# Attention scores of two head pairs issued as one TensorE operation, with a new order table, in an eight-core encoder layer

**Profiler page.** One profiled execution on the slowest core, in us unless ns is written; L12 is line 12 of the kernel. 1 busy time (PEld: TensorE's weight loads), 2 busy tenths in 40 slices (PEclk: granted clock), 3 DMA queues, 4 the chain that ended last, 5 costly groups with the idle time before them and its releaser, 6 DMA issues.

```text
span 780.8 us, 12135 instructions; the slowest of 8 cores (773.8 to 780.8 us)
## 1 busy us (share of the span) xinstructions
PE 735.8 (94%) x5079; PEld 369.5 (47%) x5079; DVE 539.2 (69%) x759; ACT 408.3 (52%) x610; POOL 57.6 (7%) x107
## 2 busy tenths in 40 slices
PE   0389999999999999999999999999999999999996
PEld 0244445665545654544444444444444544444444
DVE  2360337699898975798898989989898844444444
ACT  1633769687699896845454454544545411111113
POOL 0001100110000000110111110111111100000000
PEclk9999999999999999999999999999999999999999
DMA  8889876579505759443433334343345553333222
GB/s 207 264 246 173 226 232 136 97 134 227 174 28 186 212 159 256 103 62 53 67 55 57 57 49 68 55 66 55 43 67 54 101 75 135 112 113 119 89 107 81
DMA packets 38758, 93.71 MB, mean 120 GB/s; under 512 B 11824, under 2 KB 12208, under 8 KB 37680
## 3 DMA queue, kind: packets, MB, share of 16 engines
q0 software_dynamic: 22000, 30.02, 26.5%
q1 hardware_dynamic: 16560, 62.65, 24.2%
q10 hardware_dynamic: 144, 0.26, 0.1%
HBM read 106.16 MB, written 16.78 MB: 157 GB/s over the span
## 4 chain that ended last, share of the span: by engine, by line
PE 85%; DMA 10%; DVE 3%; ACT 1%; issue 0%; SPq 0%; DVEq 0%
PE ps L756 83%; DMA mst<-w_ada 4%; DMA xs<-x 2%; PE ps L761 2%; DMA win<-w_in 2%; DMA xr<-x 2%; DMA xs<-w_out 1%; DVE wo L793 0%; DVE xr L787 0%; DVE fy L787 0%; ACT jd L781 0%; ACT xn L781 0%; DVE yfb L850 0%; ACT yfb L781 0%; ACT pT L781 0%
## 5 line engine op out<-in xcount | busy, mean ns | idle before, releaser
L756 PE MATMUL ps<-hT,wup 128*128 128x512 bf16 x1408 | 304.5, 379 | 0.0
L756 PEld LDWEIGHTS ps<-hT,wup 128*128 128x128 bf16 x1408 | 137.6, 98 | 165.2
L756 PE MATMUL ps<-wd,aT 128*128 128x512 bf16 (+1 forms) x726 | 152.3, 373 | 0.0
L793 DVE SCALAR_TENSOR_TENSOR accv<-ps,colp_s,accv 128x1023 f32<-128x1023 f32 (+1 forms) x88 | 112.6, 1279 | 33.0 <-ACT accv L781 32.2
L793 DVE SCALAR_TENSOR_TENSOR accg<-ps,colp_s,accg 128x1023 f32<-128x1023 f32 (+1 forms) x88 | 112.6, 1279 | 3.5 <-ACT accg L781 2.0
L756 PEld LDWEIGHTS ps<-wd,aT 128*128 128x128 bf16 x726 | 71.0, 98 | 80.7
L781 ACT ACTIVATE accg<-ps,colp_s 128x1024 f32<-128x1024 f32 x44 | 53.0, 1205 | 93.4 <-PE ps L756 93.4
L756 PE MATMUL ps<-hT,win 128*128 128x512 bf16 x384 | 91.9, 389 | 3.6 <-DVE hT L830 2.2
L781 ACT ACTIVATE jd<-xd 128x1024 bf16<-128x1024 f32 (+2 forms) x18 | 17.3, 960 | 127.5 <-DVE xd L787 127.5
L781 ACT ACTIVATE sgm<-accg 128x1024 bf16<-128x1024 f32 x44 | 46.5, 1057 | 44.9 <-DVE accg L793 44.8
L781 ACT ACTIVATE pT<-ps 128x1024 bf16<-128x1024 f32 x64 | 63.7, 1020 | 5.7 <-PE ps L756 5.6
(11 more groups left out here) (131 smaller groups left out, 715.7 us busy)
## 6 DMA issues: line engine op xcount, KB each, us to landing
wup<-w_up POOLq DMA_DIRECT2D x44, 256.0 KB, 4.0
mst<-w_ada SPq DMA_DIRECT2D x8, 1024.0 KB, 7.2
xs<-x SPq DMA_DIRECT2D x16, 512.0 KB, 7.1
xr<-x SPq DMA_DIRECT2D x16, 512.0 KB, 5.3
x2s<-xr SPq DMA_DIRECT2D x16, 512.0 KB, 3.2
xd<-x2s SPq DMA_DIRECT2D x16, 512.0 KB, 3.3
y<-xd SPq DMA_DIRECT2D x15, 512.0 KB, 2.6
stb<-w_ada POOLq DMA_DIRECT2D x12, 512.0 KB, 6.6
```

Source lines behind the costliest of these rows:

```text
L756: return [e.matmul(of(), lhsT=l, rhs=r, start=s0, stop=s1) for of, l, r, s0, s1 in items]
L793: return P.add("dve", lambda e: e.scalar_tensor_tensor(out=out, in0=in0() if callable(in0) else in0, scalar=s, in1=in1() if callable(in1) ...
```

**Old kernel.**

| | before |
|---|---|
| time, median of 2 runs | 782.62 us (781.47 to 783.77) |
| time of the profiled execution | 782.36 us |
| span of its slowest core | 780.8 us (cores 773.8 to 780.8) |
| TensorE busy | 735.8 us, 94% |
| VectorE busy | 539.2 us, 69% |
| ScalarE busy | 408.3 us, 52% |
| DMA | 93.71 MB, mean 120 GB/s |
| chain that ended last | PE 85%, DMA 10%, DVE 3%, ACT 1% |

**Task.**

```python
def reference(x, c, ...):
    mod = silu(c) @ w_ada + b_ada                    # six vectors of 1024
    sh1, sc1, gt1, sh2, sc2, gt2 = split(mod)
    h = modulate(rms_norm(x, g_mix), sh1, sc1)
    proj = h @ w_in                                  # [fourier | q | k | v], 4 x 512
    y_f = rms_norm(fourier_mix(u_f, w_four), g_four_out)
    y_na = rms_norm(neighbourhood_attention(q, k, v, rpb), g_na_out)   # 8 rows x 16 columns of a 32 x 64 grid
    x = x + gt1 * (concatenate([y_f, y_na]) @ w_out)
    h2 = modulate(rms_norm(x, g_ffn), sh2, sc2)
    up = dwconv_centred(h2 @ w_up, conv_w, conv_b)   # 2 x 2816 wide
    x = x + gt2 * ((silu(up[..., :2816]) * up[..., 2816:]) @ w_down)
    return rms_norm(x, g_final)
```

**Patch.** The scores of the two head pairs of one half tile become one operation of 16 matmuls over banks 0 to 3, followed by the two exponentials and multiplications, and then by the matmuls against `Vx` of both pairs. The scheduler gets other estimates: 448 ns for the 16 score matmuls (two times 255 ns before), 120 ns for `qkx` (170 before), 56 ns for a transpose (60 before), and 95 ns whenever TensorE goes from score matmuls to others or back. The whole table `RANK` has new values, now for the stages up, down, weights of down and the last tile as well. Two evacuations of the first 1024 positions may go to ScalarE or VectorE, where they were VectorE's. The last output tile's operations have a rank of their own, and the final scaling of the tile ahead of it is cut in two halves.

```diff
--- before.py
+++ after.py
@@ -24,63 +24,56 @@
 DMA_LAT = 2300.0
 DMA_ISSUE = {"sp": 450.0, "pool": 650.0, "act": 450.0}
 DMA_FLIGHT = 2600000
-RANK = {"n0.L": 0, "n0.E": 0, "n0.P": 0, "m1.0.L": -0.322, "m1.0.E": -0.081, "m1.0.P": 3.2, "m1.1.L": 0.122, "m1.1.E": -0.084,
-    "m1.1.P": -0.15, "m1.2.L": -0.41, "m1.2.E": -0.081, "m1.2.P": 0.151, "m1.3.L": -0.446, "m1.3.E": -0.082, "m1.3.P": -0.261,
-    "w0.L": -0.163, "w1.L": 0.254, "w2.L": 0.139, "w3.L": 0.271, "n1.L": 0.125, "n1.E": 0.216, "n1.P": 0.428, "m0.0.L": 0.372,
...
+PE_SWITCH = 95.0
+RANK = {".L": 76, ".E": 76, "n0.L": 76, "n0.E": 76, "n0.P": 76, "m1.0.L": 66, "m1.0.E": 160, "m1.0.P": 157, "m1.1.L": 77, "m1.1.E": 88,
+    "m1.1.P": 234, "m1.2.L": 57, "m1.2.E": 269, "m1.2.P": 54, "m1.3.L": 0, "m1.3.E": 300, "m1.3.P": 374, "w0.L": 85, "w1.L": 288,
+    "w2.L": 97, "w3.L": 225, "n1.L": 40, "n1.E": 385, "n1.P": 336, "m0.0.L": 207, "m0.0.E": 112, "m0.0.P": 369, "m0.1.L": 154,
...
+    "up2.P": 184, "up2.E": 14, "up3.L": 229, "up3.P": 386, "up3.E": 117, "up.L": 405, "wd.L": 151, "up.P": 396, "up.E": 396, "g2.L": 405,
+    "g2.P": 405, "g2.E": 405, "down.L": 405, "down.P": 405, "down.E": 405, "last.P": 407, "last.E": 406, "last.L": 407}
@@ -102,7 +95,7 @@
 
 class Op:
     __slots__ = ("idx", "engs", "fn", "dur", "prio", "preds", "succs", "npred", "ready", "banks", "dma", "nbytes",
-                 "eng", "start", "end", "seq", "signal", "pos", "waits", "clock", "tag", "dmacount", "grp")
+                 "eng", "start", "end", "seq", "signal", "pos", "waits", "clock", "tag", "dmacount", "grp", "tiled")
 
 
 class Prog:
@@ -174,6 +167,7 @@
         op.signal = False
         op.start = None
         op.tag = tag or self.tag
+        op.tiled = op.tag in ("qk", "qkx")
         rset, wset = set(), set()
         for a in reads:
             rset |= self.reg(a)
@@ -222,6 +216,7 @@
                 d.succs.append(op)
         free = {e: 0.0 for e in ENGS}
         dma_free = [0.0]
+        tiled = False
         cand = {e: [] for e in ENGS}
         bank_owner = [None] * 8
         order = {e: [] for e in ENGS}
@@ -308,6 +303,10 @@
                 cand[x].remove(op)
             op.eng = e
             op.start = st
+            if e == "pe":
+                if op.tiled != tiled:
+                    op.start = st = max(st, free[e] + PE_SWITCH)
+                tiled = op.tiled
             for b in op.banks:
                 if b.phys is None:
                     _, c = place(b)
@@ -759,7 +758,7 @@
         def trs(banks, items, tag):
             def fn(e):
                 return [e.transpose(out=of(), in_=i, identity=ident) for of, i in items]
-            return P.add("pe", fn, 60.0 * len(items), reads=[i for _, i in items] + [ident], banks=banks, tag=tag)
+            return P.add("pe", fn, 56.0 * len(items), reads=[i for _, i in items] + [ident], banks=banks, tag=tag)
 
         def nfree(ap):
             return int(np.prod([d[1] for d in list(ap.ap)[1:]]))
@@ -908,7 +907,7 @@
                 for kk in range(2):
                     kc = 2 * cp + kk
                     EVAC(hT[tb % 3][:, kc, :], lambda kk=kk, b=b: Vb(b)[:, kk * 512:(kk + 1) * 512], 512, [(b, None)],
-                         mode=2.0, scale=G1[:, kc:kc + 1], tag="hT_ev", engs=("dve",) if tb < 2 else ("act", "dve"))
+                         mode=2.0, scale=G1[:, kc:kc + 1], tag="hT_ev")
             P.cls = c0
 
         def mod_load(blk, q):
@@ -988,7 +987,7 @@
             ts_ = slice(tb * 512, (tb + 1) * 512)
             bc_ = bcol[:, j:j + 1]
             if j < 4:
-                EVAC(kT[:, j, ts_], lambda: V(b, 0, 0, 512), 512, [(b, None)], tag="k_ev", engs=("dve",) if tb < 2 else ("act", "dve"))
+                EVAC(kT[:, j, ts_], lambda: V(b, 0, 0, 512), 512, [(b, None)], tag="k_ev")
             elif j < 8:
                 EVAC(qT[:, 4 * tb:4 * tb + 4, j - 4, :], lambda: V(b, 0, 0, 512).rearrange("p (t q) -> p t q", t=4), 512,
                      [(b, None)], scale=0.125, bias=bc_, tag="q_ev")
@@ -1071,20 +1070,21 @@
                 pex = peX[i % 2]
                 mms([(bx, None)],
                     [((lambda hp=hp, e=e: V(bx, e, hp * 64, (hp + 1) * 64)), kT[e * 64:(e + 1) * 64, hp, (jb + 4) * 128:(jb + 5) * 128],
-                      qT[e * 64:(e + 1) * 64, i, hp, 64:128], True, True) for hp in range(4) for e in range(2)], "qkx", dur=170.0)
+                      qT[e * 64:(e + 1) * 64, i, hp, 64:128], True, True) for hp in range(4) for e in range(2)], "qkx", dur=120.0)
                 ACT(pex.rearrange("p (e n) -> p e n", e=2), lambda: ps[:, bx.phys:bx.phys + 2, 0:256], AF.Exp, 512, banks=[(bx, None)], tag="expx")
                 TT("dve", px.rearrange("p e h a q -> p (e h) a q")[:, :, 1, :], pex.rearrange("p (g q) -> p g q", g=8),
                    UX.rearrange("p (g q) -> p g q", g=8), ALU.mult, 512, mode=2.0, tag="mulx")
             on = o_n[i % 2]
             for half in range(2):
                 bo = Bank(1, FB_)
-                for hp in (2 * half, 2 * half + 1):
-                    pt = pT[nun[0] % 3]
-                    nun[0] += 1
-                    bs = Bank(2, SB_)
-                    mms([(bs, None)], [((lambda c=c, e=e, bs=bs: V(bs, e, c * 128, (c + 1) * 128)),
-                                        kT[e * 64:(e + 1) * 64, hp, (jb + c) * 128:(jb + c + 1) * 128], qT[e * 64:(e + 1) * 64, i, hp, :], True, True)
-                                       for c in range(4) for e in range(2)], "qk", dur=255.0)
+                hps = (2 * half, 2 * half + 1)
+                pts = [pT[(nun[0] + k) % 3] for k in range(2)]
+                nun[0] += 2
+                bss = [Bank(2, [0]), Bank(2, [2])]
+                mms([(bs, None) for bs in bss], [((lambda c=c, e=e, bs=bs: V(bs, e, c * 128, (c + 1) * 128)),
+                                                  kT[e * 64:(e + 1) * 64, hp, (jb + c) * 128:(jb + c + 1) * 128], qT[e * 64:(e + 1) * 64, i, hp, :], True, True)
+                                                 for bs, hp in zip(bss, hps) for c in range(4) for e in range(2)], "qk", dur=448.0)
+                for hp, pt, bs in zip(hps, pts, bss):
                     pf = pt.rearrange("p e c n -> p (e c n)")
                     ACT(pf, (lambda bs=bs: ps[:, bs.phys:bs.phys + 2, :].rearrange("p b n -> p (b n)")), AF.Exp, 1024,
                         banks=[(bs, None)], tag="exp")
@@ -1102,6 +1102,7 @@
                         w = pt[:, :, c0:c1, :].rearrange("p e c n -> p e (c n)")
                         TT("dve", w, w, U[:, hp, :, sl:sl + c1 - c0, :].rearrange("p e m n -> p e (m n)"), ALU.mult, (c1 - c0) * 256, mode=2.0,
                            tag="mul")
+                for hp, pt in zip(hps, pts):
                     items = []
                     for e in range(2):
                         h = 2 * hp + e
@@ -1337,7 +1338,9 @@
             load("pool", w.rearrange("p c n -> p (c n)"), w_up[n], f"wup{n % NWUP}", 524288, tag="w_up", prio=2.5)
             if n >= 4 and n % 2 == 0:
                 c_ = (n - 4) // 2
+                P.grp = "wd"
                 load("pool", wd[:, c_, :], w_down[c_ * 128:(c_ + 1) * 128, :], f"wd{c_}", 524288, tag="w_down", prio=5.0, keys_r=[("up", n - 3)])
+                P.grp = f"up{n}" if n < 4 else "up"
             bs = [Bank(1, [4 * (n % 2) + q]) for q in range(4)]
             if n < 2:
                 bs[3].after = tuple(last_tr2)
@@ -1424,6 +1428,8 @@
             xt = xd[t % NXD]
             dma("sp", xt, x2_d[t * 128:(t + 1) * 128, :], f"xd{t % NXD}", 524288, writes=[xt], keys_r=[("x2", t)], tag="x2_in")
             if t == NT - 1:
+                P.cls = 3.9
+                P.grp = "last"
                 last_tile(t, xt)
                 break
             for dh in range(2):
@@ -1438,7 +1444,11 @@
                 TT("dve", xt[:, ds], xt[:, ds], tm, ALU.add, 512, tag="res2")
             ACT(jd, xt, AF.Square, D, accum=ss[:, 4, t:t + 1], tag="sq3")
             r_ = rms(4, t, D)
-            STT(xt, xt, r_, gfin, ALU.mult, ALU.mult, D, tag="fin")
+            if t == NT - 2:
+                for ds in (slice(0, 512), slice(512, 1024)):
+                    STT(xt[:, ds], xt[:, ds], r_, gfin[:, ds], ALU.mult, ALU.mult, 512, tag="fin")
+            else:
+                STT(xt, xt, r_, gfin, ALU.mult, ALU.mult, D, tag="fin")
             dma("sp", y_out[t * 128:(t + 1) * 128, :], xt, f"yo{t % NXD}", 524288, reads=[xt], tag="store")
 
         P.schedule()
```

**After the run.** The edit hardly moved the run time (-0.41%).

The changed kernel takes 779.56 us (median) against 782.56 us of the kernel before beside it: ratio 0.9959, 95% interval 0.9947 to 0.9971, so 3.2 us (2.3 to 4.1) faster. Of the executions 2 of the 13 before and 3 of the 14 after (there with the cores of one die at a lower granted clock) took 836 us or more; here and in the experiments the medians count such slow ones, and the ratios leave them out.

The account below looks back on a forecast made before the run. The prediction took TensorE to bound the kernel. From 782.6 us: joining -4.5, four-bank stall +1, start even, tail -0.2, better order -2, giving 776.9; forecast 777.0 us, range 770 to 784.

Parts of the forecast that it names:

- The term for joining: Attention scores on TensorE: sixteen matmuls in one group instead of two of eight save 4.5 us, all on the path.
- The stall for four banks: Attention: both exponentials must end before the next scores start; ScalarE loses time, TensorE has other work; 1 us lost.
- The start: First 80 us: second 512 positions load earlier, first projections start some 5 us later, fewer holes after; about even.
- The rival, that 2 MB ahead of the first projections cost up to 9 us: First loads: 2 MB more at 233 GB/s costs 9 us of TensorE, none won back, giving 786 us.
- the better order perhaps 2 us elsewhere: Outside joining, start and tail: the new order of operations gains perhaps 2 us.
- The tail: End of the kernel: a gain of 0.2 us.

**Why the prediction was right in direction and within its range, and which terms were off.**

The kernel before took 782.56 us and the changed one 779.56 us beside it, ratio 0.9959 (0.9947 to 0.9971), a gain of 3.2 us. Forecast were 777.0 us, within 770 to 784, a gain of 5.6 us. The direction and the main term were right; that the total came as near as it did is in part luck, as the sum below shows.

**Main cause: fewer changes between score matmuls of 64 rows and other matmuls of 128 rows.** The order of the kernel before has 120 such changes on TensorE, that of the changed one 78. In the six cores with complete records TensorE's busy time fell from 735.2 to 730.7 us on average, of which 3.8 us are the 512 full-width score matmuls (23.6 to 19.8 us, each still 217 to 218 ns long). In the kernel before a half tile's scores (two head pairs) were two groups of eight matmuls with other work between them, in the changed one they are one group of sixteen. That the changes are what costs was shown at a fixed order: an extra one-column matmul of 128 rows in the middle of each group of sixteen score matmuls made the kernel 6.1 us slower (0.0078 in the ratio; 4.7 us by the medians) than the same matmul at the head of the group, with 58 more changes, 0.105 us each (0.08 by the medians). In the timeline the scores of a half tile took 0.90 us against 0.68 us. The 42 changes that the kernel lost are worth 3.4 to 4.4 us at these prices, which agrees with the 3.8 us. The Trainium skill says under "TensorEngine Tiling (Array Packing)", Key Properties, that a change of the tiling mode, other than a change of tile within one mode, drains TensorE; these traces agree, with the 0.22 us for two changes, though they show only the price and not what the engine does in it.

**The term for joining was about right.** It stood at 4.5 us, for the ends of a group that 32 half tiles save, less those that already stood together. Measured: 3.8 us in the score matmuls, which a count of the changes gives better (42 times about 0.09 us). All busy time fell by 4.5 us, but that holds other shifts: the input projection's matmuls `ps<-hT,win` took 89.2 us instead of 91.7, and the transposes `ps<-ctab_s,xn` 20.3 instead of 18.2. From 50 to 70 us the granted clock was 0.83 to 0.91 on these six cores before and 1.00 after; that this is why the projections are shorter was not isolated.

**The stall for four banks was over-sized.** The step said that both exponentials must now end before the next scores start, because one group of sixteen takes all four score banks, and put 1 us to it. ScalarE does wait longer for score matmuls, 5.6 us before its `pT` exponentials in the kernel before and 8.2 us after (slowest core of each; groups by form: count, busy us, mean ns, idle us before and what ended it):

```profile
L781 ACT ACTIVATE pT<-ps 128x1024 bf16<-128x1024 f32 x64 | 63.7, 1020 | 5.7 <-PE ps L756 5.6
```

```profile
L780 ACT ACTIVATE pT<-ps 128x1024 bf16<-128x1024 f32 x64 | 63.0, 1022 | 8.3 <-PE ps L755 8.2
```

but TensorE, which sets the end, has other work: its idle time from 80 to 320 us rose by only 0.3 us (2.33 to 2.66), with the new order in it; the stall by itself was not isolated.

**The start was about even, as forecast: first projections some 5 us later, then fewer holes.** The second 512 positions now load ahead of most modulation weights, and also ahead of the first 512, which come at 19.97 us instead of 12.63 (loads of SyncE after; by the order table the second 512 are the first of the two):

```profile
1.50 7.75 SPq L738 DMA_DIRECT2D xs<-x  x4
...
19.97 3.25 SPq L738 DMA_DIRECT2D xs<-x  x4
```

On the slowest cores the run of projections starts at 42.03 us instead of 37.39, with the transposes of the second 512 positions done at 22.99 us instead of between the projections:

```profile
37.39 6.98 PE L756 MATMUL ps<-hT,win 128*128 128x512 bf16 x24 [1.75 <-DVE hT L830]
44.20 1.95 PE L761 MATMUL ps<-ctab_s,xn 128*128 128x128 bf16 x32
```

```profile
22.99 3.59 PE L760 MATMUL ps<-ctab_s,xn 128*128 128x128 bf16 x32 [22.99 <-DMA ctab_s<-ctab]
...
42.03 7.05 PE L755 MATMUL ps<-hT,win 128*128 128x512 bf16 x24 [1.36 <-ACT hT L823]
```

Idle time of the first 80 us: 34.0 before, 33.1 after. The rival, that 2 MB ahead of the first projections cost up to 9 us, did not come; with these loads put back behind the first weights the idle time of the first 80 us was 32.1 us.

**The step that failed: "the better order perhaps 2 us elsewhere".** No such gain was found: from 320 to 760 us the new order lost 1.0 us. There TensorE was never idle before, and is for 1.0 us on average now, 1.7 us on the slowest core. The waits of that stretch, after (the list for the kernel before is empty), and the timeline on TensorE behind the last up projection:

```profile
PE ps L755 <- DMA wup<-w_ada: 1.7, 2, 1.0
```

```profile
616.42 4.70 PE L755 MATMUL ps<-wd,aT 128*128 128x512 bf16 x21
621.80 0.62 PE L755 MATMUL ps<-wup,cs 128*128 128x128 bf16 x8 [0.69 <-DMA wup<-w_ada]
623.44 0.62 PE L755 MATMUL ps<-wup,cs 128*128 128x128 bf16 x8 [1.02 <-DMA wup<-w_ada]
```

The last three pieces of the second gate's weights are asked for at 614.86 us, when the last up projection frees their buffers, and the matmuls on them now stand 21 matmuls of the down projection behind it. In the kernel before they stood 65 such matmuls behind it, and nothing waited:

```profile
621.00 14.19 PE L756 MATMUL ps<-wd,aT 128*128 128x512 bf16 x65
635.03 1.50 PE L756 MATMUL ps<-wup,cs 128*128 128x128 bf16 x24
```

**The tail gained 0.46 us, not 0.2.** From the last matmul to the end it is 6.32 us before and 5.86 us after. The change cut the scaling of the tile ahead of the last in two and gave the last tile's operations a rank of their own; which of the two did it was not isolated.

**The sum.** Means of six cores: busy -4.52, start -0.91, 80 to 320 us +0.33, 320 to 760 us +1.02, tail -0.46, together -4.54 us (777.8 to 773.3), where the prediction added up -5.7. The term for the order was wrong by 3.0 us; the stall (0.7), the start (0.9) and the tail (0.3) came out better than forecast and hid 1.9 us of that. The metric is the slowest of eight cores, which lay 3.0 us above this mean in the profile before and 4.5 us above it after (4.4 us idle from 80 to 320 us against 2.7, 34.2 us in the first 80 against 33.1), so that 3.0 to 3.2 us of the gain show.

**What the new table does.** The parts of the span show no gain of its own, but it can't be left out. Joining alone with the old table took 794.08 us, 12 us slower than before; the changed kernel with groups of eight took 802.46 us; the kernel before with nothing but other estimates in its scheduler, and not one other operation, took 794.69 us; the changed kernel with one load rank of the new table changed (the second 512 positions later) took 797.47 us. In all four TensorE's idle time from 80 to 320 us was 9.5 to 14.0 us instead of 2.3 to 2.7. So a run that undoes one part of such a kernel measures the lost fit of the order first, and the part last.

**What to carry to other kernels.**

Count how often TensorE's order goes between matmuls of 64 rows and of 128 rows, and multiply by about 0.1 us, the price measured here; grouping matmuls of one kind pays about that much where TensorE sets the end. Here it paid although it took four PSUM banks at once, with other work for TensorE in the hole. Where a list scheduler with a fitted table makes the order, price such a part at a fixed order (an extra matmul in the middle against one at the head): the four edits here that shifted the order cost 12 to 23 us each.

**What was unexpected of the hardware.**

**Waits make busy time grow.** The kernel before with nothing but other estimates has the same matmuls and the same 120 changes, and the granted clock was 1.00 on all eight cores from 80 to 760 us. Yet TensorE's busy time rose from 735.2 to 738.2 us, besides 9.4 us more idle time behind the first 80 us. The durations of its matmul records add up to nearly the same (1557.1 and 1558.2 us, more than the busy time because matmuls overlap), so some 2 of the 3.0 us are lost overlap: TensorE was idle 8.5 times from 80 to 320 us on average before and 22.8 times then, and a matmul behind a wait doesn't overlap with the one ahead of it. In the same way busy time stayed at 735.2 us with joining alone, although the score matmuls had lost 3.8 us; on its four cores whose clock stayed full behind the first 80 us it was 734.6 us. So a wait in a stretch of small matmuls costs more than the idle time that it shows.

**The clock can fall as well.** After waits in the attention stretch TensorE's granted clock fell below full in three of the four kernels with 9.5 to 14.0 us of idle time there; with nothing but other estimates it did not. In the kernel with the loads put back, core 7, from 200 to 240 us, TensorE was idle 5.35 us and the granted clock was 0.91 on average, a mix of the two levels 1.2 and 2.4 GHz; the changed kernel was idle 1.82 us there and kept 1.00:

```profile
200.00:240.00 40.00, 34.65 (x352) 18.55 (x350) 26.20 (x51) 29.91 (x63) 0.00 (x0) 0.91 0.22 75
```

```profile
200.00:240.00 40.00, 38.18 (x429) 21.74 (x424) 36.95 (x74) 39.29 (x93) 0.00 (x0) 1.00 0.29 95
```

With joining alone the matmuls `ps<-wo,yna` took 388 ns each on cores 3 and 7, where the clock fell, instead of 380; over these 128 matmuls that is 1 us, and 0.3 us on average of the six cores.
